# Memory keys and values projected inside the HGRN chunks of a streaming encoder step

### What is the reference?

```python
m, s_h, s_r, buf = parallel_mixers(rmsnorm(h, norm_mix_g), ...)   # x @ w_in, HGRN2 and RWKV-7 branches
h = h + m @ w_out
h = h + memory_cross_attention(rmsnorm(h, norm_x_g), mem_k, mem_v, wq, wo)
h = h + hier_moe(rmsnorm(h, norm_ffn_g), ...)

def memory_kv(mem, norm_g, wk, wv):           # prompt group only; mem has 256 rows of 1024
    m = rmsnorm(mem, norm_g)
    return m @ wk, m @ wv                     # the sample group takes its keys and values from a cache

# HGRN2, per head of 128 channels: S_t = diag(exp(g_t)) S_{t-1} + k_t v_t^T,  o_t = S_t^T q_t
```

### Which lines change?

The work on the memory leaves the w_out stage. It is done in the HGRN stage instead:

- At its start SP loads mem_prompt and the sample's state (into a buffer of its own, `state_s`), then wk's and wv's units one after another. PE turns mem_prompt (`turn_mem`), and ACT makes the norm of it (`keep_mem`): two squares with a sum, one Ln, eight scaled copies out of PSUM, one Exp. The norm's factor per row is applied later, when a product is copied out, so PE sums no squares for it.
- Each iteration c = 0 to 7 takes one unit of wk or wv: one half of 8 products ahead of everything else in the iteration (`mem_rows(c, 0)`), the other between the addition to the state and the next scores. ACT copies each half out (`keep_mem_rows`). Each iteration also turns a quarter of the cached keys (c < 4) or of the new keys (`turn_keys`, 4 transposes), ahead of the addition to the state.
- The products use `bank[2]`, so the values are now turned into `bank[1]`, which the keys use too; hence two new waits on PE. The waits for the state and for `q64` move behind the first 24 products of the output.
- The tiles of this work lie in regions H and XN. So POOL writes `x_hi` and `x_lo` out in the input projection, and reads them back late in the HGRN stage. POOL also writes out mem_k, mem_v, the turned keys and the values; the w_out stage reads back keys and values.
- SP loads the next stage's first weights only when the last wv units have been used.
- The loops over chunks are written out.

```diff
@@ input projection
             @block.gpsimd
                 pool.dma_start(h_kept, flat[:, H * BW:(H + FT) * BW]).then_inc(S["h_spilled"], 16)
+                pool.wait_ge(S["x_lo"], FT)
+                for k, part in enumerate((lin.x_hi, lin.x_lo)):
+                    pool.dma_start(x_kept[k]..., part[:, :, 1:1 + N]).then_inc(S["x_spilled"], 16)
+                pool.wait_ge(S["x_spilled"], 32)
@@ HGRN, ACT
+            if cur and nxt:
+                keep_mem_rows(act, c, 0)
             if cur:
                 act.wait_ge(S["h_o"], n)
                 act.copy(by_parity(frames(B2, c * CH, CH)), h_out).then_inc(S["h_o_kept"], 1)
+                if c < NCH:
+                    keep_keys(act, c)
...
+                if cur:
+                    keep_mem_rows(act, c, 1)
@@ HGRN, PE
+            if cur and nxt:
+                mem_rows(pe, c, 0)
             if nxt:
                 pe.wait_ge(S["h_v"], m)
                 if cur:
                     pe.wait_ge(S["h_v_tok"], n)
+                if cur:
+                    pe.wait_ge(S["h_k_tok"], n)
...
+                pe.wait_ge(S["h_q64"], n)
+                if c == NCH:
+                    pe.wait_ge(S["h_state_in"], 16)
+                else:
+                    pe.wait_ge(S["h_state"], n)
...
+                if c < NCH:
+                    turn_keys(pe, c)
+                pe.wait_ge(S["h_k_tok"], n)
+                pe.wait_ge(S["h_state"], n)
...
+            if cur and nxt:
+                mem_rows(pe, c, 1)
@@ HGRN, POOL
+                pool.wait_ge(S["m_kept"], 16)
+                pool.dma_start(O["mem_v"]..., v_rows).then_inc(S["m_out"], 16)
+                pool.dma_start(v_kept..., v_rows).then_inc(S["m_out"], 16)
+                pool.wait_ge(S["m_k_out"], 16)
+                pool.dma_start(lin.x_lo[:, :, 1:1 + N], x_kept[1]...).then_inc(S["x_back"], 16)
+                pool.wait_ge(S["m_out"], 48)
+                pool.dma_start(lin.x_hi[:, :, 1:1 + N], x_kept[0]...).then_inc(S["x_back"], 16)
+                pool.wait_ge(S["x_back"], 32)
@@ HGRN, SP
                 for n in range(4):
+                    sp.wait_ge(S["m_rows"], 14 + 2 * (n // 2))
                     sp.dma_start(first_raw[n], ...)
-                sp.wait_ge(S["h_state_out"], 16)
-                sp.dma_start(state[:, :, :], I["state_hgrn"]...).then_inc(S["h_state_in"], 16)
@@ w_out stage
-                sp.dma_start(mem_tok, I["mem_prompt"]...)
                 l_sp(sp)
-                m_sp(sp)
-                sp.dma_start(O["mem_k"]..., k_mem[0]); sp.dma_start(O["mem_v"]..., v_mem[0])
-                pool.dma_start(k_mem[1], I["cache_mem_k"]...)
                 pool.dma_start(flat[:, H * BW:(H + FT) * BW], h_kept).then_inc(S["h_back"], 16)
                 pool.dma_start(v_mem[1], I["cache_mem_v"]...)
+                pool.dma_start(v_mem[0], v_kept...)
+                for k in range(2):
+                    pool.dma_start(kT[k], kT_kept[k]...)
```

More of the change, by code:

```diff
@@ L262, in leave @@
                             eng.wait_ge(S[f"slot{s}_free"], n)
[L263 to L274, removed]
+                            for o in range(UNIT // P):
+                                src = ps[:, 4 * s + 2 * o:4 * s + 2 * o + 2, 0:HALF]
+                                to = arena[:, bass.ds(i * 4 + (dst + 2 * s + o), 1), 1:1 + N].rearrange("p o (h n) -> p (o h) n", h=2)
+                                if kind == "scaled":
+                                    last = eng.tensor_tensor(to, src, scale_row[:, 0:N].rearrange("p (h n) -> p h n", h=2), ALU.mult)
+                                else:
+                                    last = eng.tensor_tensor(to, to, src, ALU.add)
                             last.then_inc(S[f"banks{s}_free"], 1)
@@ new lines, in mem_rows, with keep_mem_rows @@
+        def mem_rows(pe, u, h):
+            g = 2 * u + h
+            pe.wait_ge(S[f"m_w{u % 2}"], 16 * (u // 2 + 1))
+            if g:
+                pe.wait_ge(S["m_kept"], g)
+            else:
+                pe.wait_ge(S["memT"], FT)
+            for k in range(FT):
+                mm = pe.matmul(bank[2][:, 0:UNIT], memT[:, k, h * P:(h + 1) * P], ring[:, u % 2, k, :], start=(k == 0), stop=(k == FT - 1))
+            mm.then_inc(S["m_rows"], 1)
+        def keep_mem_rows(act, u, h):
+            act.wait_ge(S["m_rows"], 2 * u + h + 1)
+            act.wait_ge(S["m_rs"], 1)
+            to = (k_rows, v_rows)[u // 4][:, h, (u % 4) * UNIT:(u % 4 + 1) * UNIT]
+            act.activation(to, bank[2][:, 0:UNIT], ACT.Copy, scale=m_rs[:, h:h + 1]).then_inc(S["m_kept"], 1)
@@ L616, in hgrn_act, with hgrn_state @@
+        def hgrn_state(c):
+            return state_s if c == NCH else state
         def hgrn_act(act, c, cur, nxt):
@@ L797, in _ @@
                     act.activation(padded(B6, f), padded(B3, f), ACT.Ln).then_inc(S["h_g"], 1)
+                keep_mem(act)
                 act.wait_ge(S["h_b"], FT)
-                hgrn_act(act, -1, False, True)
-                with act.Fori(0, NCH - 1) as c:
-                    hgrn_act(act, c, True, True)
-                hgrn_act(act, NCH - 1, True, True)
+                for c in range(-1, NCH):
+                    hgrn_act(act, c, c >= 0, True)
                 for n in range(2):
@@ L1719, in _ @@
-                dve.wait_ge(S["keys_turned"], 1)
-                for j in range(4):
-                    dve.tensor_copy(turned(kT[0], j), quarters(j)).then_inc(S["keysT"], 1)
         S.end_stage()
```

182 lines of the change are left out of this document (93 added, 89 removed).

### Where does the old version spend its time?

One profiled execution on the slowest core, in us unless ns is written; L12 is line 12 of the kernel. 1 busy time (PEld: TensorE's weight loads), 2 busy tenths in 40 slices (PEclk: granted clock), 3 DMA queues, 4 the chain that ended last, 5 costly groups with the idle time before them and its releaser, 6 DMA issues. The chain is left out here.

```text
span 1868.2 us, 38261 instructions
## 1 busy us (share of the span) xinstructions
PE 1585.2 (85%) x16905; PEld 1347.6 (72%) x16905; DVE 646.1 (35%) x1012; ACT 465.6 (25%) x709; POOL 232.0 (12%) x324
## 2 busy tenths in 40 slices
PE   3999994887799999898989588988769839999990
PEld 2999994776799999788888576866657725555550
DVE  5111135443466566355454401022300422222214
ACT  4232222222455556221222100011301301111111
POOL 0000002000121111000000000000000044445432
PEclk7999996776899999999999799999879669999995
DMA  4222211000132231100000332320023079999954
GB/s 145 92 88 91 90 46 45 0 0 25 48 92 81 84 87 41 63 4 4 4 3 4 108 113 68 130 96 23 0 82 158 1 283 353 378 370 375 342 215 144
DMA packets 131270, 204.16 MB, mean 109 GB/s; under 512 B 23697, under 2 KB 106090, under 8 KB 122682
## 3 DMA queue, kind: packets, MB, share of 16 engines
q1 hardware_dynamic: 110198, 174.51, 26.4%
q0 software_dynamic: 20624, 27.48, 4.2%
q10 hardware_dynamic: 308, 0.09, 0.0%
HBM read 241.02 MB, written 27.56 MB: 144 GB/s over the span
## 5 line engine op out<-in xcount | busy, mean ns | idle before, releaser
L327 PE MATMUL ps<-rounded,mix_hi 128*128 128x272 f32 x640 | 185.3, 290 | 17.6 <-DVE mix_lo L352 17.6
L250 PE MATMUL ps<-arena,ring 128*128 128x272 f32 x768 | 181.8, 399 | 19.0 <-DMA ring<-in_wo_x 10.2
L328 PE MATMUL ps<-rounded,mix_hi 128*128 128x272 f32 x640 | 186.0, 291 | 0.0
L250 PEld LDWEIGHTS ps<-arena,ring 128*128 128x128 f32 x768 | 147.9, 193 | 52.4 <-DMA ring<-in_wo_x 10.3
L329 PE MATMUL ps<-rounded,mix_lo 128*128 128x272 f32 x640 | 185.4, 290 | 0.0
L2275 PE MATMUL ps<-arena,ring 128*64 128x256 f32 x1536 | 177.7, 384 | 0.0
L942 PE MATMUL ps<-rounded,first_hi 128*128 128x272 f32 x560 | 165.9, 296 | 9.9 <-DVEq L1231 9.9
L943 PE MATMUL ps<-rounded,first_hi 128*128 128x272 f32 x560 | 163.2, 291 | 0.0
L2275 PEld LDWEIGHTS ps<-arena,ring 128*64 128x64 f32 x1536 | 106.6, 138 | 55.0 <-issue 5.2
L327 PEld LDWEIGHTS ps<-rounded,mix_hi 128*128 128x128 f32 x640 | 121.8, 190 | 18.0 <-DVE mix_lo L352 18.0
L329 PEld LDWEIGHTS ps<-rounded,mix_lo 128*128 128x128 f32 x640 | 122.0, 191 | 0.0
(11 more groups left out here) (416 smaller groups left out, 2862.4 us busy)
## 6 DMA issues: line engine op xcount, KB each, us to landing
arena<-in_expert_w_gate SPq DMA_DIRECT2D x32, 1024.0 KB, 11.4
arena<-in_expert_w_up SPq DMA_DIRECT2D x32, 1024.0 KB, 13.4
arena<-in_expert_w_down SPq DMA_DIRECT2D x32, 1024.0 KB, 10.7
ring<-in_w_in SPq DMA_DIRECT2D x20, 1024.0 KB, 5.2
ring<-in_w_in SPq DMA_DIRECT2D x35, 512.0 KB, 4.0
ring<-in_w_out SPq DMA_DIRECT2D x4, 1024.0 KB, 12.7
ring<-in_wk_x SPq DMA_DIRECT2D x4, 1024.0 KB, 5.2
ring<-in_wv_x SPq DMA_DIRECT2D x4, 1024.0 KB, 5.2
```

The costliest lines, as they stand in the source:

```text
L250: mm = pe.matmul(ps[:, 4 * s + 2 * o + h, 0:HALF], ring[:, s, k, o * P:(o + 1) * P], arena[:, x + k, 1 + h * HALF:1 + (h + 1) * HALF], sta ...
L327: pe.matmul(out, hi[:, k], xh, start=(k == 0), stop=False)
L328: pe.matmul(out, hi[:, k], xl, start=False, stop=False)
```

### How fast was the old version?

| | before |
|---|---|
| median of three runs | 1872.52 us (1870.59 to 1873.01) |
| profiled execution: its own time | 1869.9 us |
| profiled execution: span | 1868.2 us |
| PE busy | 1585.2 us, 85% of the span |
| DVE, ACT, POOL busy | 646.1, 465.6, 232.0 us |
| HGRN stage | 298.1 to 485.8 us |
| w_out and memory stage | 1061 to 1219.5 us |

### Did it help?

The kernel now needs 4.6% less time.

The changed kernel takes **1786.12 us**, the median of four runs (1784.24 to 1788.95), against 1871.69 us (1870.59 to 1873.01, four runs) for the kernel before: ratio 0.954, 95% interval 0.9527 to 0.956. 1790 was forecast. The profiled execution took 1784.24 us with a span of 1782.5, so 85.7 us less than the span before of 1868.2.

A forecast was written before the change was run, and what follows sets the result against it. PE was taken to bound the HGRN stage, with its pause and the clock falling behind it, and to set the w_out stage's end. 1869.9 - 74.5 - 3.4 - 3 = 1789.0 us profiled, 1790 median; range 1780 to 1806.

The forecast's parts named there:

- The main term: w_out stage: DVE's last addition to h now ends it, at 1145.0 in place of 1219.54, -74.5 us.
- w_out's first unit: w_out stage's start: the unit, now first in its queue, lets PE start at 1077.3, -3.4 us.
- A chunk: HGRN stage: 17.02 us per chunk with the added products and transposes, if PE never waits and the clock holds.
- rivals A and B: HGRN stage: A, clock falls as before, 1821 up to 1835, chance 0.12; B, mostly half clock, slower than before, 0.03.
- The start: HGRN stage's start: PE's first half after the turned keys may meet a low clock, +1.5 us taken.
- Transposes and the clock: HGRN stage's start: by the skill's page, transposes don't raise the clock, sum 2 us longer; by the trace, no harm.
- The end: HGRN stage's end: sample's chunk in 5.9 us without its wait, norm's sums 7.7 with clock kept; stage -3 us.
- The return of x: HGRN stage's end: POOL's reads of x end at 474 to 478, hidden by 4 to 8 us of slack.
- C: HGRN stage's end: x comes back late and POOL's reads end the stage, 2 to 6 us behind, about 1794; chance 0.12.
- The spill: Input projection: writing out x beside the weight loads costs 0, or +3 us if the first reload is late.

The follow-up runs named there:

- the experiment with the wait: The changed kernel with POOL's loads in the w_out stage issued only after w_out's first unit has landed: 1774.74 us.
- the moved half: The changed kernel with the first half of each unit moved behind the chunk's output products, ahead of the turned keys: 1835.29 us.
- the megabyte more: The changed kernel with one more 1 MB write of the memory values ahead of the return of x: 1789.9 us, HGRN stage 186.3 us.

### Why the prediction came true, and where its steps were off

- **The main term**, -74.5: the removed stretch gave 75.3. The boundary behind DVE's last addition is 0.7 us to ACT's first row (1.0 to SP's first issue), not the 1.5 taken from the earlier trace rows. At the HGRN stage's end it is 1.4 from DVE's last row to SP's first issue, so the two boundaries are unlike, and the one should not have been priced by the other.
- **w_out's first unit**, -3.4: PE starts 5.05 us earlier against its stage's start than before (18.65 to 13.60). The choice to stay near the slow end was right, since POOL's loads do share the queues, as the experiment with the wait showed. What was mis-sized is the 1.5 us for a transfer's start: 13.6 us is the whole time from issue to PE. (The forecast's own terms, 1062.1 + 13.5 + 1.5, give 1077.1 and not 1077.3.) The products behind it took 0.7 us more than the 61.25 before, by a clock that rose later, as it happened to in this execution.
- **A chunk**, 17.02: measured 17.06. The halves are 3.72 us in their rows and 3.66 from start to start, where 3.45 was taken, a figure for which no row of before stands (57.37/16 is 3.59); the turned keys are 0.61 (0.54 from start to start) where 0.49 was taken. The joints took less than allowed, so that the sum came out by errors that cancel. The clock held in all eight chunks; rivals A and B did not occur. The filled pause is the reason, and the moved half shows what else would have happened: 230.6 us for the stage and 1835 in all, the upper end of A.
- **The start**, +1.5: it was about 0. `keep_mem` is done just before the scan: its last row ends at 308.3, and ACT's first exponential starts 13.50 us after the stage's start, as before. The first half came at the full rate at once (3.72).
- **Transposes and the clock.** By the rule of the Trainium skill ("TensorE: Matmul & The Clock Gate", Part 4) the first half behind c = -1 was to cost 3.45 us more. It took 3.72 us, the full-rate time. That doesn't test the rule: the values and keys of c = -1 are turned by ordinary products with the identity (`x16` for eight in the earlier trace rows), not in transpose mode, and scores stand between them. The sixteen transposes of mem_prompt in the changed kernel do test it, as the earlier trace rows does. Nothing else ran on PE, which had been idle for 12.38 us before, and the clock rose under them:

```profile
302.00:303.00 1.00, 1.00 (x7) 1.00 (x6) 1.00 (x2) 0.97 (x3) 1.00 (x1) 0.50 1.09 346
303.00:303.80 0.80, 0.74 (x5) 0.50 (x3) 0.80 (x1) 0.61 (x4) 0.73 (x2) 0.76 1.10 349
```

- **The end**, -3 for the stage: -4.05. The sample's chunk took 5.94 us (5.9 forecast) and ended 2.9 us earlier against the stage's start than before, where 1.4 was forecast; the other 1.5 is the start. The norm's sums were to take 7.7 with the clock kept or some 10 with it lost: they took 9.27, 0.8 less than before, since behind the 2.36 us of pause ahead of them the clock fell for some 3.4 us (a mean of 0.57 over 460 to 464). The remaining 0.4 is the boundary behind DVE's last product, 1.4 us and not 1.8.
- **The return of x** was hidden, but the slack of 4 to 8 us was wrong: x_hi landed 2.5 us ahead of the next stage, and of that 0.3 us was slack, as the megabyte more showed. The step that failed is the price of 9.8 us for a read of 2176 KB, which is that of a transfer nearly alone. Here the reads took 17.9 and 14.3 us, beside the writes of v, two weight pieces and the state, at 354 to 359 GB/s together. That DVE's end and not the reads came last was luck: C was much closer than its chance of 0.12 says, and one more megabyte makes it true. The hold of a GpSimd-issued transfer by DVE's copies that the Trainium skill ("SBUF — State Buffer", section "SBUF: two separate sides") would have was not put to the test: POOL issued each read within 1 us of its releaser, but DVE ran tensor_tensor rows and no copy beside either issue, and its f32 copies take 0.28 or 0.29 us each, not 0.7.
- **The spill**: 0, as taken.
- **What the forecast didn't have**: the input projection was 2.3 us shorter and the others about 1 us longer. With the spill that stage took 277.2 to 280.7 us in eight other profiled executions and without it 279.6 to 280.9 in three; the spread is wider than the 2.3 us, so they can't be put down to the change. Of the 4.8 us by which the profiled execution beat the 1789.0 forecast for it, 2.0 are this and the start of the program (3.0) less the 1.0 of the others, and are luck; the HGRN stage has 1.05 and the w_out stage 1.75. The forecast for the median, 1790, had taken only 1.0 of the 2.6 us by which the median of before lay over its profiled execution; the new median lies 1.9 over its own.

### What carries over to other kernels?

Work that comes from a stage bound by PE pays twice when it fills a short recurring pause of PE elsewhere: the pause, and the clock that the pause let fall. Find the one place where PE waits, put dense products exactly there, and look at the granted clock of the small steps behind it; the same products four steps later were worth 47 us less here. When several queues start together at a stage's head, hold back what isn't wanted first: one wait in POOL's list was worth some 8 us. And price a transfer by what shares the queues with it, not by the row of a lone one.

### What did the runs show of the hardware that was not expected?

- Forty added products of 256 columns, whose results are thrown away, made a kernel of 1871 us some 31 us faster.
- A pause of 1.36 or 1.61 us ahead of 64-column steps was followed by a half-rate clock 2.8 or 3.7 us later, while pauses of 2.27 us were survived in three of eight chunks when 7 us of dense products stood in each chunk, and pauses of 2.35 us in three of eight with none.
- With nothing but f32 transposes on PE the clock rose, in the earlier trace rows from 0.54 to 1.00 and at the start of the changed HGRN stage from 0.50 to 0.76.
- A lone 1 MB unit let PE start after 5.25 us; beside POOL's loads of 6.4 MB, the first of them issued 0.14 us behind it, it was 13.6. Being first in its own queue gave the unit no precedence over the other queue's transfers.
